# Latent attention by pairs of heads, with scaled, turned and moving probabilities

### Which function is being tuned?

```python
q_mla = jnp.concatenate([qh[..., :MLA_NOPE], q_pe], axis=-1)       # 64 + 32 columns
k_mla = jnp.concatenate([kvh[..., :MLA_NOPE], broadcast k_pe], axis=-1)
def one_block(args):                                               # 128 queries, 4 blocks
    s = einsum('bqhd,bkhd->bhqk', q_blk, k) * scale
    s = where(mask, s, finfo(float32).min)                         # causal by chunks of 64
    p = softmax(s, axis=-1)
    return einsum('bhqk,bkhe->bqhe', p, v)                         # v: 64 columns a head
o_g = gla_chunked(...); o_r = retention_chunked(...)               # 4 heads each
return concatenate([o_mla, o_gla, o_ret], axis=-1) @ w_out
```

### Which lines change?

The loop goes through pairs of heads: for each query block, first the even head, then the odd one. V's 64 columns of the two heads are the weights for the two halves of TensorE's columns, and the turned probabilities are the moving side, so that the result is already turned. VectorE therefore divides the probabilities by their sums before they are turned. The keys of two heads are made by one product, and queries and keys lie in four buffers, with the halves swapped for odd heads.

```diff
+def head_and_block(m):
+    return m // 8 * 2 + m % 2, m % 8 // 2
 # TensorE
-                    def make_k(h):
-                        pe.wait_ge(q_kept, due(q_kept, h + 1))
-                        pe.wait_ge(q_ready, due(q_ready, h + 1))
-                        at = h * (NOPE + DV)
-                        mm(ps[0:NOPE, QK_BANK, :], wkv[:, at:at + NOPE], ckv[:], start=True, stop=True).then_inc(k_psum, 1)
+                    def make_k(i):
+                        pe.wait_ge(q_kept, due(q_kept, 2 * i + 1))
+                        pe.wait_ge(q_ready, due(q_ready, 2 * i + 1))
+                        mm(ps[:, QK_BANK, :], wkv[:, 2 * i * NOPE:(2 * i + 2) * NOPE],
+                           ckv[:], start=True, stop=True).then_inc(k_psum, 1)
...
                     def turn(m):
-                        pe.wait_ge(exped, due(exped, m + 1))
+                        pe.wait_ge(scaled, due(scaled, m + 1))
...
-                    def values(m):
+                    def values(p):
+                        h, b = head_and_block(2 * p)
+                        pe.wait_ge(turn_kept, due(turn_kept, 2 * p + 2))
...
                         for kk in range(b + 1):
-                            last = mm(ps[:, OUT_BANK, b * DV:(b + 1) * DV], probT[:, m % 2, kk * P:(kk + 1) * P],
-                                      v_mla[:, kk, h * DV:(h + 1) * DV], start=kk == 0, stop=kk == b)
+                            for e in range(2):
+                                last = mm(ps[e * DV:(e + 1) * DV, OUT_BANK, b * P:(b + 1) * P],
+                                          v_mla[:, kk, (h + e) * DV:(h + e + 1) * DV],
+                                          p_of[(2 * p + e) % 3][:, kk * P:(kk + 1) * P], start=kk == 0, stop=kk == b)
...
-                    def turn_heads(i, bank):
-                        for b in range(BLK):
-                            last = nc.tensor.transpose(ps[:, bank, b * P:(b + 1) * P], pair_out[i % 2][:, b, :], ident[:])
...
                     for n in range(STEPS):
                         turn(n)
-                        if n:
-                            values(n - 1)
-                        if h + 2 < HEADS and b == 1:
-                            make_q(h + 2)
-                        if h + 2 < HEADS and b == 2:
-                            make_k(h + 2)
-                        if h and h % 2 == 0 and b == 3:
-                            turn_heads(h // 2 - 1, QK_BANK)
+                        if n and n % 2 == 0:
+                            values(n // 2 - 1)
+                        if i < HEADS // 2:
+                            if n % 8 == 0:
+                                make_q(2 * i)
+                            elif n % 8 == 2:
+                                make_k(i)
+                            elif n % 8 == 4:
+                                make_q(2 * i + 1)
                         linear(n)
                         if n + AHEAD < STEPS:
                             scores(n + AHEAD)
 # VectorE
-                    def shares(h):
-                        dve.wait_ge(exped, due(exped, BLK * (h + 1)))
-                        link(nc.vector.reciprocal(share[:, h % 2, :], total[:, h % 2, :]))
-                    def keep_head(h):
-                        dve.wait_ge(valued, due(valued, BLK * (h + 1)))
-                        tt(pair_out[h // 2 % 2][:, :, h % 2 * DV:(h % 2 + 1) * DV], ps[:, OUT_BANK, ...], share..., ALU.mult)
+                    def scale(m):
+                        width = (head_and_block(m)[1] + 1) * P
+                        dve.wait_ge(exped, due(exped, m + 1))
+                        link(nc.vector.reciprocal(share[:, 0, m % 4:m % 4 + 1], total[:, 0, m % 4:m % 4 + 1]))
+                        ts(prob[:, m % 3, 0:width], prob[:, m % 3, 0:width], share[:, 0, m % 4:m % 4 + 1], None,
+                           ALU.mult).then_inc(scaled, 1)
...
                     for n in range(STEPS):
-                        if h and b == 0:
-                            keep_head(h - 1)
-                        if b == 2:
-                            shares(h)
+                        if n + 2 < STEPS:
+                            scale(n + 2)
...
                         linear(n)
                         if n + AHEAD < STEPS:
                             tops(n + AHEAD)
 # VectorE, queries: the rotary half now also waits for ScalarE's copy of the other half
+                        dve.wait_ge(q_kept, due(q_kept, h + 1))
```

More of the change, by code:

```diff
@@ L67 @@
 C_TWICE = C_SIGN + 1
-C_HSEL = C_TWICE + 64
+C_HSEL = C_TWICE + P
 C_INV = C_HSEL + 2
@@ L111, in slot_of, with nope_rows, rope_rows @@
     return {FFN_PAIRS - 2: 4, FFN_PAIRS - 1: 3}.get(i, i % 2)
+def head_and_block(m):
+    return m // 8 * 2 + m % 2, m % 8 // 2
+def nope_rows(h):
+    return slice(h % 2 * NOPE, (h % 2 + 1) * NOPE)
+def rope_rows(h):
+    return slice((1 - h % 2) * NOPE, (2 - h % 2) * NOPE)
 def sums_slot(j):
@@ L172, in hybrid_trunk @@
         acc = sb("acc", [P, SEQ])
-        sb("first_slot_end", [P, SEQ])
+        q_spare = sb("q_spare", [P, SEQ])
         ident = sb("ident", [P, P])
@@ L260, in hybrid_trunk @@
         sign = const[:, C_SIGN:C_SIGN + 1]
-        twice = const[:, C_TWICE:C_TWICE + 2 * ROPE]
+        twice = const[:, C_TWICE:C_TWICE + P]
         head_sel = const[:, C_HSEL:C_HSEL + 2]
         inv_freq = const[:, C_INV:C_INV + 1]
-        pair_out = (kt_gla, kt_ret)
+        q_of = (qT[:, 0, :], qT[:, 1, :], acc[:], q_spare[:])
+        k_of = (kT[:, 0, :], kT[:, 1, :], sin[:], zg[:])
+        p_of = (probT[:, 0, :], probT[:, 1, :], ks_ret[:])
         further = {3: W3, 4: W4, 5: W5}
@@ L392, in hybrid_trunk @@
         q_ready = sem("q_ready", HEADS)
-        k_psum = sem("k_psum", HEADS)
+        k_psum = sem("k_psum", HEADS // 2)
         k_kept = sem("k_kept", HEADS)
         kpe_psum = sem("kpe_psum", 1)
-        kpe_copied = sem("kpe_copied", 2)
+        kpe_copied = sem("kpe_copied", 4)
         scored = sem("scored", HEADS * BLK)
@@ L401, in hybrid_trunk @@
         turn_kept = sem("turn_kept", HEADS * BLK)
-        valued = sem("valued", HEADS * BLK)
-        head_kept = sem("head_kept", HEADS)
-        heads_turned = sem("heads_turned", HEADS // 2)
+        valued = sem("valued", HEADS * BLK // 2)
+        scaled = sem("scaled", HEADS * BLK)
         block = ctx.enter_context(nc.Block())
@@ L443, in _ @@
                     sp.wait_ge(q_psum, HEADS * (stage // 3 + 1))
-                    sp.wait_ge(k_psum, HEADS * (stage // 3 + 1))
+                    sp.wait_ge(k_psum, HEADS // 2 * (stage // 3 + 1))
                     load_norm_gains(stage + 1)
@@ L688, in make_values @@
                         mm(ps[:, RING[b], :], ckv[:, b * P:(b + 1) * P],
-                           wkv[:].rearrange("p (h c) -> p h c", h=HEADS)[:, :, NOPE:NOPE + DV],
+                           wkv[:, HEADS * NOPE:],
                            start=True, stop=True).then_inc(vm_psum, 1)
                     def make_q(h):
[L693 to L698, removed]
+                        if h % 2:
+                            pe.wait_ge(k_kept, due(k_kept, h + 1))
+                        elif h:
+                            pe.wait_ge(q_kept, due(q_kept, h))
+                            pe.wait_ge(q_ready, due(q_ready, h))
                         for k in range(2):
@@ L803, in scores @@
                     def scores(m):
-                        h, b = divmod(m, BLK)
+                        h, b = head_and_block(m)
                         if b == 0:
                             pe.wait_ge(q_ready, due(q_ready, h + 1))
-                            pe.wait_ge(k_kept, due(k_kept, h + 1))
+                            pe.wait_ge(q_kept, due(q_kept, h + 1))
+                            pe.wait_ge(k_kept, due(k_kept, h // 2 * 2 + 2))
+                        if m == 8:
+                            pe.wait_ge(kpe_copied, due(kpe_copied, 4))
                         if m == 0:
                             pe.wait_ge(vm_kept, due(vm_kept, BLK))
-                        mm(ps[:, RING[m % 4], 0:(b + 1) * P], qT[:, h % 2, b * P:(b + 1) * P],
-                           kT[:, h % 2, 0:(b + 1) * P], start=True, stop=True).then_inc(scored, 1)
+                        if m >= 4:
+                            pe.wait_ge(turn_kept, due(turn_kept, m - 3))
+                        mm(ps[:, RING[m % 4], 0:(b + 1) * P], q_of[h % 4][:, b * P:(b + 1) * P],
+                           k_of[h % 4][:, 0:(b + 1) * P], start=True, stop=True).then_inc(scored, 1)
                     def turn(m):
-                        pe.wait_ge(exped, due(exped, m + 1))
-                        for kk in range(m % BLK + 1):
+                        pe.wait_ge(scaled, due(scaled, m + 1))
+                        for kk in range(head_and_block(m)[1] + 1):
                             last = nc.tensor.transpose(ps[:, RING[m % 4], kk * P:(kk + 1) * P],
@@ L820, in turn @@
                         last.then_inc(turned, 1)
-                    def values(m):
```

(139 more changed lines are left out.)

### What did one profiled run look like?

How to read it: one execution, slowest core, us unless ns; L and a number is a source line. 1 busy time by engine, 2 the same in 40 slices (tenths; PEclk the granted TensorE clock), 3 DMA queues, 4 the chain that set the end, 5 groups by cost and what they waited for, 6 DMA issues and landing times.

```text
span 1940.6 us, 31226 instructions
## 1 busy us (share of the span) xinstructions
PE 1908.9 (98%) x12792; PEld 1711.4 (88%) x12792; DVE 1225.4 (63%) x1631; ACT 792.0 (41%) x1148; POOL 637.2 (33%) x490
## 2 busy tenths in 40 slices
PE   7999999999999999999999999999999999999998
PEld 6999988897668999998899999889966789999886
DVE  5888843534555788872578888344354467888523
ACT  5344433334454444442443444232344544444322
POOL 3566500002230566620045664000022325666000
PEclk9999999999999999999999999999999999999999
DMA  4233233321003123323312333332200122222321
GB/s 164 88 109 108 103 121 125 102 100 44 1 23 130 46 108 108 108 109 131 130 44 88 108 108 109 130 131 95 86 22 3 64 87 88 106 93 105 127 101 66
DMA packets 27370, 180.43 MB, mean 93 GB/s; under 512 B 3298, under 2 KB 3460, under 8 KB 7300
## 3 DMA queue, kind: packets, MB, share of 16 engines
q1 hardware_dynamic: 25760, 174.15, 25.1%
q10 hardware_dynamic: 1508, 4.87, 0.8%
HBM read 176.91 MB, written 2.10 MB: 92 GB/s over the span
## 4 chain that ended last, share of the span: by engine, by line
PE 95%; ACT 1%; DVE 1%; issue 1%; DMA 0%; SPq 0%; POOLq 0%; POOL 0%; DVEq 0%; ACTq 0%
PE ps L461 27%; PE ps L463 27%; PE ps L462 27%; PE ps L811 2%; PE ps L700 1%; PE ps L829 1%; PE ps L473 1%; PE ps L621 1%; PE ps L623 1%; PE ps L622 1%; PE ps L709 1%; PE ps L818 1%; PE ps L762 0%; PE ps L756 0%; DMA raw<-stream 0%
## 5 line engine op out<-in xcount | busy, mean ns | idle before, releaser
L461 PE MATMUL ps<-xH,WH 128*128 128x256 f32 (+2 forms) x1424 | 427.5, 300 | 3.0 <-DVE xL L1314 3.0
L463 PE MATMUL ps<-xH,WL 128*128 128x256 f32 (+2 forms) x1424 | 424.9, 298 | 0.0
L462 PE MATMUL ps<-xL,WH 128*128 128x256 f32 (+2 forms) x1424 | 424.9, 298 | 0.0
L462 PE MATMUL ps<-TL,WH 128*128 128x256 f32 x1216 | 344.5, 283 | 0.0
L463 PE MATMUL ps<-TH,WL 128*128 128x256 f32 x1216 | 344.5, 283 | 0.0
L461 PE MATMUL ps<-TH,WH 128*128 128x256 f32 x1216 | 344.5, 283 | 0.0
L1265 DVE TENSOR_TENSOR WL<-raw,WH 128x2048 fp32r<-128x2048 f32 x62 | 143.0, 2307 | 264.4 <-ACT WH L925 249.5
L461 PEld LDWEIGHTS ps<-xH,WH 128*128 128x128 f32 (+1 forms) x1424 | 273.4, 192 | 11.8 <-issue 4.3
L462 PEld LDWEIGHTS ps<-xL,WH 128*128 128x128 f32 (+1 forms) x1424 | 273.3, 192 | 8.5 <-issue 1.0
L463 PEld LDWEIGHTS ps<-xH,WL 128*128 128x128 f32 (+1 forms) x1424 | 273.3, 192 | 7.6
L461 PEld LDWEIGHTS ps<-TH,WH 128*128 128x128 f32 x1216 | 233.6, 192 | 0.0
(11 more groups left out here) (249 smaller groups left out, 3655.1 us busy)
## 6 DMA issues: line engine op xcount, KB each, us to landing
raw<-stream SPq DMA_DIRECT2D x156, 1024.0 KB, 4.8
norm_g<-norm_gains SPq DMA_DIRECT2D x12, 512.0 KB, 5.3
x<-x_in SPq DMA_DIRECT2D x4, 512.0 KB, 8.1
wq<-w_q_up ACTq DMA_DIRECT2D x4, 512.0 KB
out<-x SPq DMA_DIRECT2D x4, 512.0 KB, 2.7
const<-consts ACTq DMA_DIRECT2D x2, 578.5 KB
wkv<-w_kv_up ACTq DMA_DIRECT2D x2, 512.0 KB
cos<-positions ACTq DMA_DIRECT2D x2, 256.0 KB
```

What stands on the lines that cost most here:

```text
L461: mm(dst, wh, xh, start=start, stop=False)
L462: mm(dst, wh, xl, start=False, stop=False)
L463: return mm(dst, wl, xh, start=False, stop=stop)
```

### How fast was the old version?

| what | value |
|---|---|
| median of three runs | 1942.8 us |
| the profiled execution: its own time, and its span | 1942.39 us, 1940.6 us |
| TensorE busy (matmuls) | 1908.9 us, 98% of the span |
| VectorE busy | 1225.4 us, 63% |
| ScalarE busy | 792.0 us, 41% |
| GpSimd busy | 637.2 us, 33% |
| chain that ended last: TensorE's share | 95% |
| attention loop of the first layer, 487 to 583 us (96 us): TensorE, VectorE, ScalarE busy | 93.1, 52.0, 49.1 us |
| granted TensorE clock in that stretch | 0.98 |
| attention loop of the second layer, about | 1440 to 1540 us |

### What happened to the run time?

The kernel now needs 0.6% more time.

The changed kernel takes 1954.83 us (median of four runs, 1954.12 to 1957.3), the kernel before 1943.16 us beside it. The ratio is 1.006, with a 95% interval of 1.0042 to 1.0077: slower, by 11.7 us, small (0.6%) but clear of the runs' spread.

The account below looks back on a forecast made before the run. VectorE's loop was to replace TensorE as the limit: near 65 us serial, some 22 other work, about 7 waits, 94 against 96 us. Of TensorE's 12 us a layer, 2 to 4 would remain: 1936 us, range 1919 to 1951.

Parts of the forecast that it names:

- TensorE is spared 12 us a layer: TensorE, attention loop: products with V 16.8 to 10.5 us, keys save 4, turnings 1.8; about 12 us a layer.
- VectorE gets a serial loop of top, exponential and scaling, near 65 us a layer: VectorE, attention loop: about 2.8 us for the widest block, 1.3 for the narrowest; 32 blocks near 65 us.
- VectorE's other work is 22 us: VectorE, attention loop: queries, states, masks, norms and low halves take some 22 us.
- Its other waits are about 7 us: VectorE, attention loop: waits for ScalarE in between its other work, about 7 us.
- Of TensorE's saving, 2 to 4 us a layer are left: Whole layer: of 12 us, 2 to 4 remain, chiefly at the start, in the middle and in the tail.
- VectorE loop of 94 us: VectorE, attention loop: serial loop, other work and waits estimated at 94 us, where the loop took 96.
- The strongest way to the other side: longer waits inside VectorE's loop, 1950 us: VectorE's loop: ScalarE held by TensorE's order, 6 us a layer more, 1950 us; slower overall given 0.26.
- 93.1 of 96 us busy: TensorE, a layer's attention loop before the change (487 to 583 us): claimed close to the limit.

### Why was the prediction wrong?

The forecast was 1936 us, with a range of 1919 to 1951; the changed kernel took 1954.8, slower than the kernel before and not faster.

The main cause of the outcome: the change puts VectorE's scaling of a block between the row maxima (tops) of two blocks. The scaling waits for ScalarE's exponential, the exponential for the top before it, and the next top for the scaling, so VectorE and ScalarE take turns instead of working side by side. With the same instructions and the tops found first, the kernel took 1940.6 us, 14.3 us less than the changed kernel's 1954.8 and level with the 1942.4 of the kernel before. With that scaling put into the kernel before, it went from 1942.4 to 1959.7 us.

Point by point:

- *TensorE is spared 12 us a layer.* Right for the single product, too high for the sum: TensorE's busy time from 478 us to the beginning of the last products with V fell from 104.3 to 96.1 us, 8.2 us a layer. In the changed kernel that stretch holds 6.8 us at the lower clock (granted clock 0.50), in the kernel before 3.4, about 1.7 us of the difference (an estimate); the rest was not parted. Products in alternating column halves took 0.13 us each, as forecast. This agrees with the Trainium skill, TensorEngine Tiling (Array Packing), Key Properties, where different tiles may load weights and multiply in parallel: the trace has the first products of the two halves begin together, at 533.19 us.
- *VectorE gets a serial loop of top, exponential and scaling, near 65 us a layer.* Right in kind and size. VectorE was busy 24.2 us with tops, memsets and factors, 5.2 with reciprocals and 13.7 with scalings, and waited 20.3 us for the exponential: 63.4 us. From one wide block's top to the next it took 2.57 us, where 2.8 was forecast.
- *VectorE's other work is 22 us.* Right: about 23.3 us between the first top and the last scaling (five pairs of state updates 4.8, six queries 4.1, masks 6.8, norms 2.9, two low halves 2.4, three pairs' low parts 2.1, a mean 0.2).
- *Its other waits are about 7 us.* This is the step that failed. The loop lasted from 485.73 to 588.77 us, 103.0 us; less 63.4 and 23.3, 16.3 us of other waits and gaps are left. The trace names most of them: 6.6 us for scores, 5.5 for the copies of the queries, 2.1 for the copied scores of the linear attentions, and gaps of under 0.1 us between instructions that need each other's result. I had taken waits from the kernel before, where VectorE has slack. So the loop came to 103 us and not to 94, and the last products with V moved back by 6.0 us a layer, where 2 to 4 us of gain were forecast.
- *Of TensorE's saving, 2 to 4 us a layer are left.* The runs without the loop's wait put this in doubt too. With the scaling left out altogether, so that this loop does not exist, the kernel gained 4.8 us in both layers, 2.4 a layer; with the tops found first it gained 1.9, which is within the noise. A VectorE loop of 94 us is unlikely to have given more, though no run had one.
- *The strongest way to the other side: longer waits inside VectorE's loop, 1950 us.* That is what happened, and by more: 9 us a layer and not 6. The reason given, that ScalarE is itself held by TensorE's order, is only in part what the trace shows: 7.6 us were waits for ScalarE's copies, and 6.6 us waits for TensorE's scores themselves.

Removing one such wait does not help by its length. VectorE's new wait for the copied queries, 6.2 and 2.7 us a layer in the trace, is worth nothing that can be measured: without it the kernel took 1954.0 us. The loop still lasted 103.0 us, and VectorE waited 9.0 us for scores and not 6.6. So the waits are not a sum whose terms can be taken away one by one, and what sets their total is not settled. The scaling's arithmetic is a smaller part. With one column multiplied and every wait kept, the kernel took 1950.6 us, 4.2 less than the changed one, for 13.8 us less of VectorE's work.

The gain of TensorE is a second lesson. I priced it fully, in case nothing else bound, from 93.1 of 96 us busy. But the kernel before with 48 of 80 products with V a layer left out was busy 17.9 us less on TensorE and gained only 11.8, and the changed kernel without any scaling took 1937.6 us, 4.8 less than before, with TensorE busy 17.1 us less. TensorE was nearly, not wholly, the limit, and the loop's chain from scores to the products with V (top, exponential, turning, copy) is close behind it. The runs do not settle what more the pair scheme loses. At the share seen with fewer products, 17.1 us would have brought some 11 (an estimate, 17.1 x 11.8 / 17.9), and they brought 4.8. Candidates in the trace are VectorE's wait for the copied queries, which without the scaling may count, two wide blocks in a row, and a longer stretch at a lower clock (granted clock 0.92 against 0.96 between 540 and 583 us, about 1.7 us a layer, an estimate). None of them was tried alone in the kernel without the scaling.

### What carries over to other kernels?

When an operation that waits for another engine is put into an in-order list, look at what stands behind it: here the next block's row maximum, which feeds that same engine. Take the circle's time (top to top, 2.57 us for a wide block) times the number of blocks, add all other work *and* all other waits of that list, and compare it with the loop; here the waits rose from the 7 us assumed to 16.3. Work for the next block goes ahead of the wait for this one; here that one move was worth 14.3 us. And read a saving of busy time between the same two instructions of both kernels: between fixed times it came out as 14.2 us a layer here, and was 8.2.

### What did the runs show of the hardware?

The scaling costs more than I had taken: for one column 0.21 us where I had expected 0.1, for the widest block 0.49 us where I had taken 0.43. By form, in the changed kernel, 478 to 600 us (busy us, mean ns, idle us before):

```profile
L1668 DVE TENSOR_SCALAR prob<-prob,share 128x512 f32<-128x512 f32 x8 | 3.9, 487 | 0.3
...
L1668 DVE TENSOR_SCALAR prob<-prob,share 128x128 f32<-128x128 f32 x8 | 3.4, 428 | 0.3
```

Undisturbed, a 128-wide block took 0.29 us and a 512-wide one 0.49: 0.2 us for 384 more columns, about 0.52 ns a column, where the row maximum, read from PSUM, goes from 0.291 to 0.692 us, 1.04 ns a column. By the Trainium skill, VectorE: DVE Perf Modes, Mode 2×_2P, a float32 operation on one SBUF tensor reads it through both ports at two results a cycle; the trace agrees with half the time a column.

The mean of 0.428 us for the narrow blocks comes from two long ones, 0.57 and 1.14 us. The longest began while GpSimd worked on SBUF tensors too. VectorE, and then GpSimd:

```profile
572.48 1.14 DVE L1668 TENSOR_SCALAR prob<-prob,share 128x128 f32<-128x128 f32 x1
573.53 0.73 DVE L1629 SCALAR_TENSOR_TENSOR heads<-heads,gains_all,ps 128x512 f32<-128x512 f32 x1
```

```profile
572.26 1.27 POOL L1827 TENSOR_TENSOR heads<-heads,f_first 128x512 f32<-128x512 f32 x1
573.49 1.27 POOL L1821 TENSOR_TENSOR xL<-heads,xH 128x512 fp32r<-128x512 f32 x1
```

It took 1.14 us instead of 0.29 and ended at 573.6 us, about when GpSimd passed from one instruction to the next. This fits the Trainium skill, GPSIMD Engine Reference, Specifications, by which GpSimd's way to SBUF is shared with VectorE's two-port modes. Four of the 32 blocks of the first layer took longer than their width's usual time, each beside an instruction of GpSimd, while others beside one did not; in all it cost 1.3 us of the 13.7 us of scaling (an estimate, eight blocks of each width at 0.29, 0.35, 0.42 and 0.49 us make 12.4). No run took it away by itself.
